# Nine gate/up units as seven block products each (Strassen), on sums that DMA makes in DRAM

### Which function is being tuned?

```python
D_FF = -(-8 * D_MODEL // (3 * 256)) * 256        # 2816
...
    h = rmsnorm_2(x, ffn_norm_g[l])
    x = x + (jax.nn.silu(h @ w_gate[l]) * (h @ w_up[l])) @ w_down[l]
return rmsnorm_2(x, final_norm_g)
```

### What was edited?

The gate/up units from the third on (START = 2) become seven block products each, over halves of k (512 rows), of the columns (gate and up are the two halves) and of the tokens (256). Their right operands are the quarters of the normed activations and sums of them, made and split once before unit 2; rB and the gain go into xT beforehand (normed). Their left operands are the given weight quarters, reordered on the host, and sums of them. All sums of weight blocks, for gate/up and for down, are made in DRAM: SyncE's queue copies a piece, GpSimd's queue adds another to it (copy_for_sum, add_sum), 8 pieces of 4 sums, spread over the chunks of the whole kernel. The sums on DVE and their stores go away. The weight blocks are split 1024 elements at a time, hi by ACT, lo by POOL for the first seven and by DVE then. The down operands s3 and s4_a12 go through DRAM, and two of the last norm's four row blocks are worked on before the last split of down weights.

```diff
-    for i in range(DFF // 256):
-        unit(f"f{i}", D, 4, [("w_gate_2", 256 * i, 256), ("w_up_2", 256 * i, 256)])
+    for i in range(START):
+        unit(f"f{i}", D, 4, [("gate", 256 * i, 256), ("up", 256 * i, 256)])
...
+PAIRS, HT, KH = DFF // 256, S // 2, KD // 2
+BLOCK = KH * 256
+BLOCKS = 7 * (PAIRS - START)
 SEVENTH, LAST_TWO = PAIRS, PAIRS + 3
 STEPS = LAST_TWO + 6
 FIRST_FOUR = (("p6", 3, 3), ("p1", 1, 0), ("p5", 2, 1), ("p4", 0, 2))
+STAGES = ("q1", "q6", "q45", "q45", "q2", "q7", "q3")
+GIVEN, SUM = 0, 1
+BLOCK_FROM = ((GIVEN, 0), (SUM, 1), (GIVEN, 3), (SUM, 0), (GIVEN, 1), (SUM, 2), (SUM, 3))
+SUMS_UP = ((0, 2, GIVEN, 3), (2, 2, GIVEN, 0), (1, 0, SUM, 0), (3, 1, SUM, 1))
+SUMS_DOWN = ((0, 0, GIVEN, 1), (3, 1, GIVEN, 3), (2, 3, SUM, 0), (1, 2, SUM, 2))
+UP_COLS, DOWN_COLS = CH, CH
+SUM_STEPS = ([(SUMS_UP, at, min(UP_COLS, (PAIRS - START) * BLOCK - at)) for at in range(0, (PAIRS - START) * BLOCK, UP_COLS)]
+             + [(SUMS_DOWN, at, min(DOWN_COLS, PAIRS * S - at)) for at in range(0, PAIRS * S, DOWN_COLS)])
+COPY_AFTER = (7, 8, 9, 10, 11, 12, 13, 14, 15, 16, 17, 18, 19, 20, 21, 22, 23, 24, 25, 26, 27, 28, 29, 30, 31, 33, 34, 35, 36, 38, 39, 40)
+ADD_AFTER = (15, 16, 19, 20, 21, 22, 23, 24, 25, 26, 27, 28, 29, 30, 31, 33, 34, 35, 36, 39, 40, 43, 55, 56, 57, 58, 59, 60, 61, 62, 63, 64)
...
+        for stage, banks in (("q1", (0, 1)), ("q6", (2, 3)), ("q45", (4, 5)), ("q2", (0, 1)), ("q7", (2, 3)), ("q3", (4, 5))):
+            fill(f"{stage}.{i}", banks)
...
+        up_sums = nc.dram_tensor("up_sums", (4, P, (PAIRS - START) * BLOCK), F32, kind="Internal").ap()
+        down_sums = nc.dram_tensor("down_sums", (4, P, PAIRS * S), F32, kind="Internal").ap()
+        s3_dram = nc.dram_tensor("s3_scratch", (P, PAIRS * HT), F32, kind="Internal").ap()
+        s4_a12_dram = nc.dram_tensor("s4_a12_scratch", (P, PAIRS * S), F32, kind="Internal").ap()
...
+        def block_of(buf, n):
+            return buf[:, (n_chunks + n % 4 // 2) % 2, BLOCK * (n % 2):BLOCK * (n % 2) + BLOCK]
+        def block_done(eng, n):
+            f, i = START + n // 7, n % 7
+            if i == 2:
+                eng.wait_ge(block_used, n // 7 + 1)
+            else:
+                wait_filled(eng, f"{STAGES[i]}.{f}", 1)
+        def given_or_sum(which, table, c0, n):
+            kind, at = which
+            if table is SUMS_UP:
+                return dram["gate_up"][at][:, START * BLOCK + c0:START * BLOCK + c0 + n] if kind == GIVEN else up_sums[at][:, c0:c0 + n]
+            return dram["down"][at][:, c0:c0 + n] if kind == GIVEN else down_sums[at][:, c0:c0 + n]
...
+            def copy_for_sum(m):
+                table, c0, n = SUM_STEPS[m // 4]
+                to, given, _, _ = table[m % 4]
+                sp_.dma_start(given_or_sum((SUM, to), table, c0, n),
+                              given_or_sum((GIVEN, given), table, c0, n)).then_inc(sum_copied[m // 4], 16)
             for c in range(2, len(CHUNKS)):
                 load(c)
+                if c in COPY_AFTER:
+                    copy_for_sum(COPY_AFTER.index(c))
...
+            for i in range(4):
+                sp_.wait_ge(sum_added[i], 16 * len(SUM_STEPS))
+            for n in range(BLOCKS):
+                if n < 4:
+                    sp_.wait_ge(w_hi_ready, n_chunks - 1 + n // 2)
+                    sp_.wait_ge(w_lo_ready, n_chunks - 1 + n // 2)
+                else:
+                    sp_.wait_ge(block_lo, n - 3)
+                sp_.dma_start(block_of(w_raw, n), given_or_sum(BLOCK_FROM[n % 7], SUMS_UP, BLOCK * (n // 7), BLOCK)).then_inc(block_landed[n % 4], 16)
...
+            def add_sum(m):
+                table, c0, n = SUM_STEPS[m // 4]
+                to, _, kind, other = table[m % 4]
+                pool.wait_ge(sum_copied[m // 4], 64)
+                if kind == SUM:
+                    pool.wait_ge(sum_added[m % 4 - 2 if m % 4 == 2 else 2], 16 * (m // 4 + 1))
+                pool.dma_start(given_or_sum((SUM, to), table, c0, n), given_or_sum((kind, other), table, c0, n),
+                               accum_op=ALU.add).then_inc(sum_added[m % 4], 16)
...
+            for n in range(7):
+                pool.wait_ge(block_hi, n + 1)
+                pool.tensor_tensor(out=block_of(w_lo, n), in0=block_of(w_raw, n), in1=block_of(w_hi, n).bitcast(F32),
+                                   op=ALU.subtract).then_inc(block_lo, 1)
...
+            def t_high(i):
+                act.wait_ge(t_made, (1, 3, 4, 3, 1, 5, 1)[i])
+                act.activation(t_hi[i][:], t_given[i], ACT.Copy).then_inc(t_split_hi, 1)
+            def block_high(n):
+                if n >= BLOCKS:
+                    return
+                act.wait_ge(block_landed[n % 4], 16 * (n // 4 + 1))
+                if n < 4:
+                    wait_used(act, n_chunks - 2 + n // 2)
+                else:
+                    block_done(act, n - 4)
+                act.activation(block_of(w_hi, n), block_of(w_raw, n), ACT.Copy).then_inc(block_hi, 1)
...
+            def late(f):
+                for g in range(2):
+                    wait_emptied(act, f"q3.{f}", g)
+                act.activation(gg[:, :, HT:S], gg[:, :, HT:S], ACT.Silu).then_inc(late_silu, 1)
+            ahead("f0")
+            x_out(0)
+            hi_through(UNITS["f1"][0] + 1)
+            x_out(1)
+            silu(0)
+            for i in range(4):
+                t_high(i)
+            first_high(0)
+            for i in range(4, 7):
+                t_high(i)
+            block_high(0)
+            block_high(1)
+            silu(1)
+            block_high(2)
+            for f in range(START, PAIRS):
+                n = 7 * (f - START)
+                block_high(n + 3)
+                block_high(n + 4)
+                for g in range(2):
+                    wait_filled(act, f"q1.{f}", g)
+                    if f > START:
+                        wait_emptied(act, f"q45.{f - 1}", g)
+                    else:
+                        act.wait_ge(t_split_lo, 7)
+                    empties(act.activation(fm1[:, g, :], bank_of(f"q1.{f}", g)[:, 0:HT], ACT.Copy), f"q1.{f}", g)
+                if f > START:
+                    late(f - 1)
+                block_high(n + 5)
+                block_high(n + 6)
+                first_high(f - 1)
+                block_high(n + 7)
+                if f == PAIRS - 1:
+                    down_high(0)
+                block_high(n + 8)
+                for g in range(2):
+                    wait_filled(act, f"q2.{f}", g)
+                    act.wait_ge(ff_done, f)
+                    empties(act.activation(gg[:, g, 0:HT], bank_of(f"q2.{f}", g)[:, 0:HT], ACT.Silu), f"q2.{f}", g)
+                block_high(n + 9)
+            down_high(1)
+            late(PAIRS - 1)
+            down_high(2)
+            first_high(PAIRS - 1)
...
+                if d == STEPS - 1:
+                    for n in range(2):
+                        fin_square(n, 0)
+                        fin_square(n, 1)
+                        fin_root(n)
+                        fin_first_half(n)
...
+            def block_low(n):
+                if 7 <= n < BLOCKS:
+                    dve.wait_ge(block_hi, n + 1)
+                    dve.wait_ge(block_lo, n)
+                    minus(block_of(w_lo, n), block_of(w_raw, n), block_of(w_hi, n).bitcast(F32)).then_inc(block_lo, 1)
+            def normed(k):
+                wait_filled(dve, "xt", 4 * (k // 4) + 3)
+                return dve.scalar_tensor_tensor(out=xT[:, k, :], in0=xT[:, k, :], scalar=gv[:, GV["ffn"] + k:GV["ffn"] + k + 1],
+                                                in1=rB[:], op0=ALU.mult, op1=ALU.mult)
...
+            def operands(f, made):
+                link(made)
+                minus(held[:, 0, :], first_raw[:, 1, :], first_raw[:, 2, :])
+                link(minus(first_raw[:, 2, :], first_raw[:, 2, :], first_raw[:, 0, :]))
+                link(minus(first_raw[:, 3, :], first_raw[:, 2, :], first_raw[:, 1, :]))
+                plus(held[:, 1, :], held[:, 2, :], first_raw[:, 3, :]).then_inc(ff_done, 1)
+            def late_gates(f):
+                for g in range(2):
+                    wait_filled(dve, f"q3.{f}", g)
+                    empties(plus(gg[:, g, HT:S], bank_of(f"q3.{f}", g)[:, HT:S], uu[:, g, :]), f"q3.{f}", g)
+            def tell(ins, n):
+                ins.then_inc(t_made, 1)
+                dve.wait_ge(t_made, n)
+            gates_out(0, fg, 0)
+            for k in range(4):
+                normed(k)
+            gates_out(0, fu, 2)
+            for k in range(4, KD):
+                last = normed(k)
+            tell(last, 1)
+            b11, b12, b21, b22 = (xT[:, a:a + KH, c:c + HT] for a in (0, KH) for c in (0, HT))
+            t_n1, t_t2, t_t4, t_n3 = (t[:] for t in t_raw)
+            tell(minus(t_n1, b11, b12), 2)
+            tell(plus(t_t2, b22, t_n1), 3)
+            minus(t_t4, t_t2, b21).then_inc(t_made, 1)
```

(212 more changed lines are left out.)

269 lines of the change are left out of this document (90 added, 179 removed).

### Where does the old version spend its time?

One profiled execution on the slowest core, in us unless ns is written; L12 is line 12 of the kernel. 1 busy time (PEld: TensorE's weight loads), 2 busy tenths in 40 slices (PEclk: granted clock), 3 DMA queues, 4 the chain that ended last, 5 costly groups with the idle time before them and its releaser, 6 DMA issues.

```text
span 1194.8 us, 15712 instructions
## 1 busy us (share of the span) xinstructions
PE 1174.9 (98%) x5744; PEld 978.3 (82%) x5744; DVE 803.4 (67%) x1597; ACT 587.6 (49%) x1027; POOL 449.5 (38%) x266
## 2 busy tenths in 40 slices
PE   9999999999999999999999999999999999999997
PEld 8878778888888887789778787788888888888886
DVE  5779774784717446799981775764356788776686
ACT  6553574477522454548683787423432222224455
POOL 1417453335444324212362676344344344430000
PEclk9999999999999999999999999999999999999999
DMA  8204662202332532242221401523356564655752
GB/s 272 80 34 132 183 181 72 89 18 72 107 113 81 176 106 71 71 161 91 71 40 36 142 1 59 189 76 102 104 209 214 198 215 150 211 197 190 264 187 86
DMA packets 88795, 150.90 MB, mean 126 GB/s; under 512 B 16776, under 2 KB 43528, under 8 KB 88080
## 3 DMA queue, kind: packets, MB, share of 16 engines
q1 hardware_dynamic: 83680, 131.04, 33.5%
q10 hardware_dynamic: 5040, 18.88, 4.3%
HBM read 127.86 MB, written 15.75 MB: 120 GB/s over the span
## 4 chain that ended last, share of the span: by engine, by line
PE 82%; DVE 10%; ACT 3%; POOL 2%; issue 2%; DMA 0%; SPq 0%; DVEq 0%; ACTq 0%; POOLq 0%
PE bank L2108 62%; PE bank L2424 8%; PE bank L2172 2%; PE bank L2204 2%; PE bank L2186 2%; PE bank L2250 2%; DVE sc L1651 2%; DVE m L1647 1%; DVE sqS L1797 1%; POOL w_lo L838 1%; PE bank L2148 1%; PE bank L2289 1%; DVE rp L1397 1%; ACT w_hi L941 0%; DVE mqT L1848 0%
## 5 line engine op out<-in xcount | busy, mean ns | idle before, releaser
L821 POOL TENSOR_TENSOR w_lo<-w_raw,w_hi 128x2048 fp32r<-128x2048 f32 (+3 forms) x67 | 301.9, 4505 | 515.6 <-ACT w_hi L909 458.4
L2108 PE MATMUL bank<-aH,w_hi 128*128 128x512 f32 x832 | 331.2, 398 | 2.6 <-DVE mqT L1848 1.1
L2108 PE MATMUL bank<-aH,w_lo 128*128 128x512 f32 x832 | 324.7, 390 | 0.0
L2108 PE MATMUL bank<-aL,w_hi 128*128 128x512 f32 x832 | 318.1, 391 | 0.0
L909 ACT ACTIVATE w_hi<-w_raw 128x2048 fp32r<-128x2048 f32 (+4 forms) x63 | 117.5, 1865 | 198.9 <-PE bank L2108 178.4
L2108 PEld LDWEIGHTS bank<-aH,w_hi 128*128 128x128 f32 x832 | 157.0, 189 | 33.6 <-issue 4.4
L2108 PEld LDWEIGHTS bank<-aL,w_hi 128*128 128x128 f32 x832 | 156.3, 188 | 33.5
L2108 PEld LDWEIGHTS bank<-aH,w_lo 128*128 128x128 f32 x832 | 156.9, 189 | 27.7
L2108 PE MATMUL bank<-uH,w_hi 128*128 128x512 f32 x192 | 74.9, 390 | 0.3 <-DVE uL L1869 0.2
L2108 PE MATMUL bank<-uL,w_hi 128*128 128x512 f32 x192 | 74.7, 389 | 0.0
L2108 PE MATMUL bank<-uH,w_lo 128*128 128x512 f32 x192 | 74.7, 389 | 0.0
(11 more groups left out here) (392 smaller groups left out, 2328.3 us busy)
## 6 DMA issues: line engine op xcount, KB each, us to landing
w_raw<-in_w_in SPq DMA_DIRECT2D x21, 1024.0 KB, 5.0
w_raw<-in_w_gate SPq DMA_DIRECT2D x22, 512.0 KB, 3.8
w_raw<-in_w_up SPq DMA_DIRECT2D x22, 512.0 KB, 4.8
third_raw<-in_w_down ACTq DMA_DIRECT2D x9, 1024.0 KB, 4.9
w_raw<-in_w_merge SPq DMA_DIRECT2D x8, 1024.0 KB, 4.9
w_raw<-in_w_out SPq DMA_DIRECT2D x8, 1024.0 KB, 5.0
sums_scratch<-third_raw ACTq DMA_DIRECT2D x9, 768.0 KB, 3.7
w_raw<-sums_scratch SPq DMA_DIRECT2D x6, 768.0 KB, 6.6
```

The costliest lines, as they stand in the source:

```text
L821: pool.tensor_tensor(out=w_lo[:, c % 2, 0:n], in0=w_raw[:, c % 2, 0:n], in1=w_hi[:, c % 2, 0:n].bitcast(F32), op=ALU.subtract).then_inc(w_ ...
L2108: ins = pe.matmul(o, l, r, start=(kk == 0 and operand == ROUNDED and m == 0), stop=(kk == total - 1 and operand == REST), skip_group_check ...
```

### How long did it take before?

| | |
|---|---|
| time, median of 3 | 1196.08 us (1195.7 to 1196.68) |
| the profiled execution | 1196.68 us, its span 1194.8 us |
| PE, PEld busy | 1174.9 us (98%), 978.3 us (82%) |
| DVE, ACT, POOL busy | 803.4 us (67%), 587.6 us (49%), 449.5 us (38%) |
| chain that ended last | PE 82% of the span (L2108 62%, L2424 8%), DVE 10% |
| DMA | 150.90 MB, mean 126 GB/s |
| granted clock | 0.997 |

### What was expected?

PE was taken to bind from unit 2 to the end. 1196.1 - 24.5 + 3 - 0.5 = 1174.1 us, put at 1175 for a chance of DVE falling behind; range 1170 to 1187.

### Faster or slower?

New time over old: 1.0107, so slower.

The changed kernel takes 1208.76 us (median of 4, 1208.32 to 1210.71) against 1196.27 us for the kernel before beside it: a ratio of 1.0107, 95% interval 1.0092 to 1.0122. It was forecast at 1175 us and is slower.

What follows compares the result with a forecast made beforehand.

Steps and rivals of the forecast that it cites:

- 24.5 us saved on PE: Units of the gate/up stage: nine units go from 195.9 us to 171.3 us, 24.5 us less, all on the path.
- 3 us given back for waits: Before unit 2, DVE norms x and makes and splits seven operands; 3 us allowed for late operands and small waits.
- 0.5 us gained at the end: End of the kernel: the reordered end saves an estimated 0.5 us.
- the 11 us of PE work per weight chunk: Whole kernel: copies and adds in DRAM go under about 11 us of PE work per chunk.
- a count of 53 in 6 us: Earlier 256-column product: 53 matmuls start in 6 us, 113 ns each, so weight loads don't set a floor.
- 17.5 of 19.0 us a unit: Gate/up units: DVE's splits, operand steps, products and corrections take some 17.5 us of the unit's 19.0; fits, barely.
- The way to slower that was named: DVE and adding transfers fall behind together, units last 23 us, time about 1210 us; slower overall was given 0.06.

### Why was the prediction wrong?

The prediction was 1175 us, from 24.5 us saved on PE, 3 us given back for waits and 0.5 us gained at the end. The kernel took 1208.76 us, 12.5 us more than before. The misses are about 34 us in all, in four terms: 11.8 us for the adds by the profiled executions, 10.4 for the pace of the matmuls, 7.4 for the end and 4.6 for the start of unit 2.

**The adds in DRAM: the main cause of the slower time, 13.6 us.** The prediction said that copies and adds go unseen under the 11 us of PE work per weight chunk. With the 32 adds alone left out the kernel took 1195.18 us instead of 1208.76, and 1195.07 us with the copies left out too, so the copies without the adds were as free as said and the adds on top of them weren't. (13.6 us is the difference of the times; between the profiled executions unit 0 began 12.8 us later than without the adds, and 11.8 us later than in the kernel before.) An add of 1 MB takes 10 to 12 us to land and 30.4 MB of adds hold the engines for 12.4% of the span, where 30.4 MB of copies hold them for 6.1%. Where adds, copies and a weight load meet, the DMA share is 1.0, a load of w_out took 18.07 us from its issue where the kernel before had it 10.5 us behind, one of w_o_mla 14.88 us against 9.8, and PE stood idle for 6.4 and 4.1 us and ran at half clock for a while after the first stop. Both loads stand behind a load of 2 MB of activations, so they land later than most even without adds. GpSimd's splits just ahead of these stops stand where they stood without the adds (1.71 us behind the issue of the late load at the first, 1.58 us ahead of it at the second, in both kernels), so it is the loads that are late and not GpSimd's queue. The miss in the reasoning is that I compared the mean traffic with the mean PE time: the chunks are two deep, so what counts is the longest landing of one load, and the prediction had no row for an adding DMA at all. The Trainium skill, in DMA: Bandwidth & Descriptors under Queues, rings and completion order, says that each DMA engine goes round robin between the queues it has work for, a packet at a time; a load that is late beside the adds and on time beside the copies alone fits that, but no run here separates it from the mere amount of work.

**The pace of a half-width matmul: 10.4 us.** The prediction said that a matmul of half the width takes half the time, 113.3 ns, and took that from a count of 53 in 6 us. It is 120.2 ns: in the changed kernel 1368 of them take 164.39 us. With the kernel before changed only so that 864 matmuls of 512 columns became 1728 of 256, the time rose from 1195.86 to 1207.43 us. So a matmul has a fixed part: 226.7 - 512/2.4 = 13.4 ns, and 120.2 - 256/2.4 = 13.5 ns; matmuls of 384 and 288 columns in the kernel before fit the same sum, those of 208 columns are slower than it (0.111 us for 0.100). It was there to be read: in the kernel before, matmuls of 256 columns start at 528.73, 528.85, 528.97 and 529.09 us. The count was misread, since a window also counts the matmul that reaches into it: (6 + 0.28) us / 53 is 118.5 ns. A unit streams one eighth fewer columns (168 x 256 against 96 x 512) but has 168 fixed parts for 96, so nine units save 195.9 - 9 x 168 x 0.1202 = 14.2 us and not 24.5. The Trainium skill, in TensorE: Matmul & The Clock Gate under Back-to-back issue gap, has the isolated gap as N / 2.4 + 2.5 ns with the array warm; a fixed part as such agrees, its size here is 13.4 ns, and the measurement decides.

**The reordered end: 6.9 us lost where 0.5 was to be gained.** Two of the last norm's row blocks were put in front of the last split of down weights on ACT and DVE. That was in the diff, and the prediction saw only that it begins earlier. The split then came at 1187.99 us, PE stood idle for 4.06 us, and its last 30 matmuls took 9.57 us where 6.8 is their pace at full clock. With these two blocks put back behind the split the kernel took 1204.41 us, and the stretch from the down product's start to the end went from 117.5 to 111.5 us.

**The start of unit 2: 7.6 us where 3 were allowed.** Here the mechanism was named (operands late behind DVE, slow beside POOL), and the size was too small. PE's waits there are 3.6 us for GpSimd's split and 1.6 and 0.7 us for DVE; the rest, 1.7 us, falls where the granted clock was 0.78 and then 0.88 (900 to 910 us). The kernel in which POOL could split the first blocks early took 1210.08 us, as the changed one did; PE's wait only moved from POOL to DVE. So DVE's queue is the likelier cause: four more norm steps after the last turned tile, 7.11 us of them, then sums, splits and unit 0's products before unit 1's gates. That it is, was argued from the trace and not shown by a run.

**What held.** DVE doesn't fall behind in the steady state: 31.85 of 40 us, where the prediction had 17.5 of 19.0 us a unit, and the block loads of 0.5 MB come in time at a DMA share of 0.66:

```profile
940.00:980.00 40.00, 40.00 (x335) 40.00 (x335) 31.85 (x47) 19.88 (x27) 0.00 (x0) 1.00 0.66 201
```

The sum by what was measured is -14.2 + 7.6 + 11.8 + 6.9 - 0.4 = +11.7 us in the profiled executions, whose spans differ by 11.7. With the adds left out, the end put back and the first blocks split early, the kernel took 1191.53 us, 0.44% under the kernel before: Strassen's products give about 14 us, of which the start takes back 8. That kernel lacks its sums, so the gain isn't had by it.

**The way to slower that was named.** The prediction's strongest rival gave about 1210 us, near the measured time, but by units that last 23 us because DVE and the adds fall behind together. The units took 168 x 0.1202 = 20.2 us and DVE and the block loads kept up with them, so the nearness of that number is chance: the adds did their harm hundreds of us earlier.

The range was too narrow for its reason: three of the four terms were outside the one stage that was costed from rows.

### What carries over to other kernels?

Cost a split into narrower matmuls by their start-to-start times at the new width, read from successive starts and not from a window's count; here a fixed part per matmul ate 10.4 of 24.5 us that a fast algorithm was to save. Traffic that is moved under idle DMA time has to fit beside the tightest load of the double buffer and not in the mean, and an adding DMA is to be priced, by what was measured here, as two copying ones. Before work is moved ahead in an engine's queue, look which split or evacuation behind it feeds PE: here 4 us of idleness also brought a stretch at half clock.

### What was not expected of the hardware?

- Adding DMA from GpSimd's queue, DRAM to DRAM, takes twice the engine time of a copy (12.4% against 6.1% of the engines' span for 30.4 MB) and a load in another queue, which lands about 10 us behind its issue without the adds, took 18.07 us; copies alone, in the load's own queue, don't do that. Whether the engines' time alone does that, or something in the path of the adding, no run here tells apart.
- After an idle gap of 4.06 us TensorE was granted 0.50, 1.2 GHz, and the first matmuls of 512 columns start 0.43 us apart (1191.60, 1192.02 and 1192.45 us), so a gap costs more than its length: the last 30 took 2.8 us more than at full clock. The window, PE alone:

```profile
1185.00:1190.00 5.00, 1.98 (x9) 0.95 0.49 191
1190.00:1195.00 5.00, 3.97 (x9) 0.50 0.05 19
```

- DVE operations that read two SBUF operands stretch towards POOL's length beside it (POOL's seven splits there took 2.88 us each): at the start of unit 2 a product of 256 elements took 2.62 us, and 0.42 us where POOL was idle (DVE's timeline of the changed kernel).

```profile
892.76 0.42 DVE L1535 TENSOR_TENSOR held<-fg,fu 128x256 f32<-128x256 f32 x1
...
910.38 2.62 DVE L1535 TENSOR_TENSOR held<-fg,fu 128x256 f32<-128x256 f32 x1
```

The Trainium skill, in SBUF — State Buffer under Who interferes with whom, says that a DVE instruction with two SBUF inputs contends with a GpSimd instruction that reads SBUF; the trace agrees.
